# Nine gate chunks of an up projection: two fp32r products of 140 columns in place of one of 280

**Trace summary.** How to read it: one execution, slowest core, us unless ns; L and a number is a source line. 1 busy time by engine, 2 the same in 40 slices (tenths; PEclk the granted TensorE clock), 3 DMA queues, 4 the chain that set the end, 5 groups by cost and what they waited for, 6 DMA issues and landing times.

```text
span 378.1 us, 7463 instructions; the slowest of 8 cores (375.4 to 378.1 us)
## 1 busy us (share of the span) xinstructions
PE 362.9 (96%) x2897; PEld 333.7 (88%) x2897; DVE 246.4 (65%) x481; ACT 202.3 (54%) x435; POOL 45.7 (12%) x93
## 2 busy tenths in 40 slices
PE   7899999999999999999999999999999999999992
PEld 6797787889999998878895999999999999989881
DVE  1658989987988764857454514157676676668773
ACT  2377554318455658496565210356656665756551
POOL 0033030000200000000000000213221223330111
PEclk9999999999999999999999999999999999999997
DMA  7998467506800002999999528988999999999801
GB/s 160 328 347 276 132 167 214 190 0 178 267 3 0 2 1 57 267 333 327 297 308 349 130 91 233 274 281 235 296 285 294 273 296 287 300 286 311 273 2 61
DMA packets 24994, 79.52 MB, mean 210 GB/s; under 512 B 4088, under 2 KB 5240, under 8 KB 24448
## 3 DMA queue, kind: packets, MB, share of 16 engines
q1 hardware_dynamic: 24816, 78.92, 68.2%
q10 hardware_dynamic: 144, 0.14, 0.2%
HBM read 77.43 MB, written 1.62 MB: 209 GB/s over the span
## 4 chain that ended last, share of the span: by engine, by line
PE 74%; DVE 12%; ACT 6%; DMA 4%; issue 2%; SPq 0%; POOL 0%; DVEq 0%; ACTq 0%
PE bank L1317 28%; PE bank L1371 13%; PE bank L1307 9%; PE bank L1551 5%; DVE flo L1207 4%; PE bank L1466 2%; PE bank L1554 2%; PE bank L1457 2%; PE bank L1543 2%; PE bank L1445 2%; PE bank L1478 2%; DMA x<-in_x 2%; ACT fhi L884 2%; PE bank L1493 2%; DMA ring<-in_wstream 2%
## 5 line engine op out<-in xcount | busy, mean ns | idle before, releaser
L1317 PE MATMUL bank<-h,ring 128*128 128x140 f32 (+1 forms) x544 | 73.7, 292 | 0.2 <-DVE h L992 0.2
L1317 PEld LDWEIGHTS bank<-h,ring 128*128 128x128 f32 x544 | 70.9, 190 | 1.1 <-issue 0.5
L1317 PE MATMUL bank<-xn,ring 128*128 128x140 f32 x512 | 63.1, 283 | 0.0
L1317 PEld LDWEIGHTS bank<-xn,ring 128*128 128x128 f32 x512 | 61.7, 190 | 0.0
L1207 DVE TENSOR_TENSOR flo<-ring,fhi 128x1024 bf16<-128x1024 f32 x31 | 38.2, 1263 | 9.8 <-ACT fhi L884 9.8
L1060 DVE SCALAR_TENSOR_TENSOR c_sb<-u_sb,prm,c_sb 128x170 f32<-128x170 f32 x120 | 39.0, 393 | 0.0
L884 ACT ACTIVATE fhi<-ring 128x1024 fp32r<-128x1024 f32 x31 | 31.3, 1047 | 2.8 <-DMA ring<-in_wstream 2.7
L1371 PE MATMUL bank<-hhi,whi 128*128 128x384 f32 (+1 forms) x96 | 31.5, 328 | 0.0
L1371 PE MATMUL bank<-hhi,wlo 128*128 128x384 f32 (+1 forms) x96 | 31.3, 326 | 0.0
L1371 PE MATMUL bank<-hlo,whi 128*128 128x384 f32 (+1 forms) x96 | 31.3, 326 | 0.0
L1551 PE MATMUL bank<-gparts,fhi 128*128 128x276 f32 x176 | 29.9, 305 | 1.3 <-POOL gparts L626 0.6
(11 more groups left out here) (191 smaller groups left out, 629.4 us busy)
## 6 DMA issues: line engine op xcount, KB each, us to landing
ring<-in_wstream SPq DMA_DIRECT2D x117, 512.0 KB, 6.3
xst<-in_xw SPq DMA_DIRECT2D x8, 512.0 KB, 5.5
ck<-in_ck SPq DMA_DIRECT2D x4, 1024.0 KB, 12.3
cv<-in_cv SPq DMA_DIRECT2D x4, 1024.0 KB, 14.0
x<-in_x SPq DMA_DIRECT2D x2, 400.0 KB, 6.3
prm<-in_prm SPq DMA_DIRECT2D x1, 767.5 KB, 9.2
x<-in_x SPq DMA_DIRECT2D x1, 560.0 KB, 11.9
ring<-in_wstream SPq DMA_DIRECT2D x2, 256.0 KB, 7.0
```

The source lines that it names most:

```text
L1317: mm = pe.matmul(out_of(name)[:, at:at + n], chunk(c, k), x[:, k, :], start=(k == 0), stop=(k == KT - 1))
```

**Starting point.**

| what | value |
|---|---|
| time, median of 3 runs | 381.15 us (380.69 to 382.10) |
| profiled execution: its time, its span on the slowest core | 380.04 us, 378.1 us |
| spans of the eight cores | 375.4 to 378.1 us, granted clock 0.995 to 0.997 |
| TensorE matmul, weight load, VectorE, ScalarE, GpSimd busy | 96%, 88%, 65%, 54%, 12% |
| high products of the split chunks (L1551 from `xparts`) | 72 records, 261.7 to 321.2 us |
| ScalarE copy of the second half (L918) | 9, 277 ns each |
| VectorE add of the halves (L1252) | 9, 304 ns each |
| VectorE taps read from SBUF `upg`, from a bank (L1244) | 451 ns, 359 ns each |

**Task.**

```python
up, new_ffn = causal_dwconv(rmsnorm(x, norm2_g) @ w_up, ffn_buf, ffn_dw_w, ffn_dw_b)   # D 1024 -> 2F 5632, width 3
gate, val = jnp.split(up, 2, axis=-1)
x = x + (jax.nn.silu(gate) * val) @ w_down                                             # F 2816 -> D 1024
```

**Patch.** The second high product is put into the same 140 columns as the first, so that all three sums meet in the bank; the copy and the addition that joined the halves go, and the taps read the bank directly. In the trace a matmul brings a weight load of its own.

```diff
-            read_by[f"upg{i}"] = (g_whole, UP_SPLIT.index(i) + 1) if i in UP_SPLIT else (g_tap0, i + 1)
+            read_by[f"upg{i}"] = (g_tap0, i + 1)
...
-            def gate_low(i):
-                if i in UP_SPLIT:
-                    ready(act, f"upg{i}")
-                    act.activation(upg[:, i % 3, 0:CN], out_of(f"upg{i}")[:, CN:2 * CN], ACT.Copy).then_inc(up_low_in, 1)
...
-                first_tap(i, 0, upg[:, i % 3, :] if i == 0 or i in UP_SPLIT else out_of(f"upg{i}"), tail_done, g_tap2)
+                first_tap(i, 0, upg[:, 0, :] if i == 0 else out_of(f"upg{i}"), tail_done, g_tap2)
...
-            def low_added(i):
-                if i in UP_SPLIT:
-                    dve.wait_ge(up_low_in, UP_SPLIT.index(i) + 1)
-                    x = upg[:, i % 3, 0:CN]
-                    dve.tensor_tensor(x, out_of(f"upg{i}")[:, 0:CN], x, ALU.add).then_inc(g_whole, 1)
...
-                taps_of(i, 0, upg[:, i % 3, :] if i == 0 or i in UP_SPLIT else out_of(f"upg{i}"), g_tap2, g_tap1, g_tap0)
+                taps_of(i, 0, upg[:, 0, :] if i == 0 else out_of(f"upg{i}"), g_tap2, g_tap1, g_tap0)
...
                 for k in range(KT):
-                    high_parts(out_of(f"upg{i}")[:, 0:2 * CN], c, k, xparts[:, k], k == 0)
+                    high_parts(out_of(f"upg{i}")[:, 0:CN], c, k, xparts[:, k, 0, :], k == 0)
+                    high_parts(out_of(f"upg{i}")[:, 0:CN], c, k, xparts[:, k, 1, :], False)
```

More of the change, by code:

```diff
@@ L923, in gate_first @@
                     act.wait_ge(up_added, 1)
-                elif i in UP_SPLIT:
-                    act.wait_ge(g_whole, UP_SPLIT.index(i) + 1)
                 else:
                     ready(act, f"upg{i}")
-                first_tap(i, 0, upg[:, i % 3, :] if i == 0 or i in UP_SPLIT else out_of(f"upg{i}"), tail_done, g_tap2)
+                first_tap(i, 0, upg[:, 0, :] if i == 0 else out_of(f"upg{i}"), tail_done, g_tap2)
             def silu(i):
@@ L948, in _ @@
                     silu(i - 1)
-                gate_low(i)
                 gate_first(i)
@@ L1260, in _ @@
                         dve.tensor_tensor(xparts[:, y, 1, :], xn[:, y, :], xparts[:, y, 0, :].bitcast(F32), ALU.subtract).then_inc(xlo_done, 1)
-                low_added(i)
                 for c in LO_IN[i]:
                     ffn_lo(c)
-                taps_of(i, 0, upg[:, i % 3, :] if i == 0 or i in UP_SPLIT else out_of(f"upg{i}"), g_tap2, g_tap1, g_tap0)
+                taps_of(i, 0, upg[:, 0, :] if i == 0 else out_of(f"upg{i}"), g_tap2, g_tap1, g_tap0)
                 dve.wait_ge(state_done, 1)
```

**Effect.** Slower: a run takes 1.3% more time than it did.

| | before | after |
|---|---|---|
| time, median of 4 runs | 381.17 us (380.69 to 382.10) | 386.60 us (386.53 to 386.77) |
| ratio, 95% interval | | 1.0134 (1.0113 to 1.0155) |
| profiled execution: time, slowest core's span | 380.04 us, 378.1 us | 386.65 us, 384.8 us |
| TensorE records | 2897 | 2969 |

The account below looks back on a forecast made before the run. The prediction took TensorE to bound the kernel where the change acts: 6.6 us more for nine split chunks, less about 0.7 us given back in the down stage, makes 387.0 us, with a range from 380.3 to 391.0 us.

Parts of the forecast that it names:

- TensorE sets the pace where the change acts: Up stage: TensorE is busy all 47.00 us from 269 to 316 us, so a split chunk's added TensorE cost reaches the end.
- the copy and addition that join the halves are hidden behind it: Split chunks: joining takes VectorE 0.30 and ScalarE 0.28 us a chunk, beside TensorE and hidden.
- The weight load limits the short product: High products of split chunks: about 105 ns of load port for 128 columns, hidden under 280 activation columns, not under 140.
- The price set: Sixteen high products of a split chunk: 110 ns each, 1.76 us in all, 0.73 us more a chunk.
- About 0.7 us comes back in the down stage: Down stage: earlier hand-back of the place and VectorE and ScalarE time saved may give back about 0.7 us.
- The case of a full fp32 price: High products: 140 fp32r columns cost as much as full fp32, 240 ns each, 25 us more, near 405 us.
- The case that nothing changes: High products: load not the limit, 64 ns each, sixteen in 1.02 us as eight do now; 380.5 us with dropped joining.
- the nine chunks were priced at 6.6 us: Nine split chunks of the up stage: sixteen short high products in each add 6.6 us in all.

**Why the prediction was right.**

The main cause of the measured loss: each matmul brings its own weight load, loads of 128 columns of 4-byte weights follow one another no faster than every 109 ns, and a product of 140 columns is too short to hide it. Sixteen such products take 1.74 us where eight of 280 columns took 1.03 us, in a stretch where TensorE is busy all the time: 0.71 us a chunk, nine chunks, 6.4 us. With half the weight columns in every second product the sixteen fell to 1.37 us, and with half the activation columns they only fell to 1.71 us. With the split into two products alone, put into two halves and joined as before, the sixteen took 1.74 us as well and the kernel 1.0148 of the time before. The time went from 381.17 to 386.60 us; 387.0 was forecast.

Point by point:

- *TensorE sets the pace where the change acts, and the copy and addition that join the halves are hidden behind it.* Right. The matmuls follow one another in the chain of waits before and after, and from 269 to 316 us TensorE is busy 47.00 us of 47.00 in both. With the product of 280 columns kept and only the copy and the addition taken out (the product W_hi times x_lo then goes unused), the kernel took 0.9997 of the time before (0.9984 to 1.0011).
- *The weight load limits the short product.* Right, and shown by cutting the weight columns; that all 128 outputs can go at 64 ns for 140 columns is shown by the product of 280, which takes 128. The size came from the durations of three other loads: 188 ns for 128 columns, 137 for 64, 110 for 32. Their differences give 0.8 ns a column and 105 ns for 128, though no load in the kernel before stood bare. The price set was 110 ns a product; measured were 109. The Trainium skill (TensorE: Matmul & The Clock Gate, LDWEIGHTS) gives the load as its number of columns over 1.2 in ns, an estimate of 107 for 128 columns and of 53 for 64. The traces agree for fp32r weights, with 109 ns a product for 128 columns and, for 64, 62 ns, where the 140 columns of the product take over. They don't agree for bf16 weights: those products load 128 columns each too and take 64 ns, and there the measurement decides.
- *About 0.7 us comes back in the down stage.* Over-sized. TensorE's wait for GpSimd at the start of that stage (0.2 to 0.7 us on six cores) did vanish, but it was worth 0.45 us on the mean core. The reason given, an earlier hand-back of the place and time saved on VectorE and ScalarE, is enough but not needed: the wait vanished with the copy and addition left out and the 280-column products kept, and it also vanished with two products of 140 columns and the join kept, where TensorE is merely slower and the other engines have more time.
- *The case of a full fp32 price, 240 ns a product and 25 us in all,* didn't occur: a product took 109 ns. (25 us more leads to 406 us; the 405 stated is a little low.)
- *The case that nothing changes, 64 ns a product,* failed on the load. 64 ns is about what a product of 140 columns takes with half the weight columns (62 ns) or with bf16 weights (64 ns).

The forecast was 0.4 us high. Two of its terms were a little off, in opposite directions: the nine chunks were priced at 6.6 us, where the chain of waits gives 6.4, and the time given back at 0.7 us, where the profiles show 0.45. With both as measured the sum is 381.17 + 6.4 - 0.45 = 387.1 us. The 0.5 us from there to 386.60 is less than runs scatter: the kernel before took 380.69 to 382.10 us in these runs and 380.03 beside the experiments. So the size of the loss was foreseen from its cause; that the forecast lies within 0.4 us is in part luck.

**What to carry to other kernels.**

When weights change with every matmul, as here, price a product by the longer of its columns and its own weight load, and read the load from the differences between loads of several widths, not from the duration of one (188 ns here, for a load that costs 109). One wide product that shares a load (here 280 columns, 128 ns) beats two narrow ones (2 x 109 ns), even if its halves must be joined afterwards, as long as the joining runs on engines that have time. Taking work off an engine that isn't the bottleneck is worth measuring alone first: here it took away a wait of 0.45 us on the mean core in the profile, and nothing that the times could measure.

**What the runs showed of the hardware.**

Below the load's limit the activation columns hardly count: 70 columns in place of 140 in every second product took 0.03 us off sixteen. Full and half loads, mixed one after the other, add up to the price of each by itself: 109 ns for the full load and 64 ns for 140 columns make 1.38 us for sixteen, and 1.37 was measured, so the change of width cost nothing that shows. And it made no difference whether two products in a row went into the same 140 columns of a bank or into its two halves: 1.74 us for sixteen both times.
